# Eleven of the twelve gate pairs multiplied in wide form, with their seven PSUM banks copied to SBUF

**Trace summary.** One profiled execution on the slowest core, in us unless ns is written; L12 is line 12 of the kernel. 1 busy time (PEld: TensorE's weight loads), 2 busy tenths in 40 slices (PEclk: granted clock), 3 DMA queues, 4 the chain that ended last, 5 costly groups with the idle time before them and its releaser, 6 DMA issues.

```text
span 2770.3 us, 41204 instructions
## 1 busy us (share of the span) xinstructions
PE 2765.0 (100%) x14822; PEld 2401.9 (87%) x14822; DVE 2112.8 (76%) x3539; ACT 1279.6 (46%) x1735; POOL 428.1 (15%) x579
## 2 busy tenths in 40 slices
PE   9999999999999999999999999999999999999999
PEld 7888888888889999888889988888888888888888
DVE  7776777677777877444468988888888888888884
ACT  5444443444333334333345555555555554555554
POOL 1022154324400000000100111111101111110112
PEclk9999999999999999999999999999999999999999
DMA  5464585666535555444455665666656666666667
GB/s 177 149 179 107 168 201 126 186 185 128 112 119 159 169 171 181 138 142 144 144 167 142 148 141 140 137 137 145 136 139 137 142 140 135 143 136 139 138 144 164
DMA packets 187447, 410.98 MB, mean 148 GB/s; under 512 B 22288, under 2 KB 50320, under 8 KB 186128
## 3 DMA queue, kind: packets, MB, share of 16 engines
q1 hardware_dynamic: 120240, 283.90, 33.5%
q0 software_dynamic: 67040, 124.82, 24.6%
HBM read 347.81 MB, written 112.72 MB: 166 GB/s over the span
## 4 chain that ended last, share of the span: by engine, by line
PE 98%; DVE 1%; DMA 0%; SPq 0%; ACT 0%; issue 0%; DVEq 0%
PE bank L2336 17%; PE bank L2049 12%; PE bank L2051 12%; PE bank L2050 12%; PE bank L2342 9%; PE bank L2433 6%; PE bank L2432 6%; PE bank L2436 6%; PE bank L2289 3%; PE bank L2290 3%; PE bank L2291 3%; PE bank L2397 2%; PE bank L2399 2%; PE bank L2398 2%; PE bank L2123 1%; DMA w_raw<-wstream 0%
## 5 line engine op out<-in xcount | busy, mean ns | idle before, releaser
L1002 ACT ACTIVATE w_hi<-w_two 128x896 fp32r<-128x896 f32 (+1 forms) x528 | 433.1, 838 | 448.7 <-DVE w_two L1794 406.4
L1801 DVE TENSOR_TENSOR w_lo<-w_two,w_hi 128x896 fp32r<-128x896 f32 (+1 forms) x528 | 496.9, 953 | 87.5 <-ACT w_hi L1002 87.4
L2336 PE MATMUL bank<-v_parts,w_hi 128*128 128x512 f32 x2072 | 503.8, 391 | 0.0
L2336 PEld LDWEIGHTS bank<-v_parts,w_hi 128*128 128x128 f32 x2072 | 379.6, 188 | 72.7
L2049 PE MATMUL bank<-u_hi,w_hi 128*128 128x512 f32 x1000 | 393.9, 394 | 0.2 <-DVE w_lo L1170 0.2
L2051 PE MATMUL bank<-u_hi,w_lo 128*128 128x512 f32 x1000 | 389.6, 390 | 0.0
L2050 PE MATMUL bank<-u_lo,w_hi 128*128 128x512 f32 x1000 | 389.4, 389 | 0.0
L696 POOL DMA_DIRECT2D out_t<-stage x168 | 142.6, 850 | 1158.5 <-ACT stage L1074 1122.6
L1170 DVE TENSOR_TENSOR w_lo<-w_raw,w_hi 128x1024 fp32r<-128x1024 f32 x189 | 230.4, 1222 | 111.9 <-ACT w_hi L714 109.8
L2342 PEld LDWEIGHTS bank<-v_parts,w_lo 128*128 128x128 f32 x2072 | 268.1, 191 | 11.5
L2342 PE MATMUL bank<-v_parts,w_lo 128*128 128x256 f32 x2072 | 271.7, 283 | 0.0
(11 more groups left out here) (310 smaller groups left out, 5244.2 us busy)
## 6 DMA issues: line engine op xcount, KB each, us to landing
w_two<-wslots SPq DMA_DIRECT2D x504, 256.0 KB, 2.7
w_raw<-wstream SPq DMA_DIRECT2D x189, 512.0 KB, 3.5
out_t<-stage POOLq DMA_DIRECT2D x168, 256.0 KB, 4.7
sums_scratch<-wfirst POOLq DMA_DIRECT2D x72, 448.0 KB, 5.8
g_raw<-sums_scratch SPq DMA_DIRECT2D x48, 448.0 KB, 3.3
g_raw<-wgates SPq DMA_DIRECT2D x48, 256.0 KB, 3.0
w_two<-sums_scratch SPq DMA_DIRECT2D x24, 448.0 KB, 3.2
sums_scratch<-sums_scratch POOLq DMA_DIRECT2D x72, 128.0 KB, 4.4
```

Source lines behind the costliest of these rows:

```text
L1002: act.activation(w4_hi[ring][:, 0:width], w4_raw[ring][:, 0:width], ACT.Copy).then_inc(w4_hi_ready, 1)
L1801: dve.tensor_tensor(w4_lo[ring][:, 0:width], w4_raw[ring][:, 0:width], w4_hi[ring][:, 0:width].bitcast(F32), ALU.subtract).then_inc(w4_rea ...
L2336: return nc.tensor.matmul(bank[j].rearrange("p (a c) -> p a c", a=2), w4_hi[ring][:, w * P:(w + 1) * P], both, start=kp == 0, stop=kp == K ...
```

**Timings so far.**

| | before |
|---|---|
| time, median of 3 | 2772.21 us (2771.5 to 2772.53) |
| the profiled execution's own time | 2771.78 us |
| its span in the trace | 2770.3 us |
| PE / DVE / ACT busy, share of the span | 100% / 76% / 46% |
| share of the chain of waits that ended last: PE | 98% |
| lines 2289, 2290 and 2291 (the gate pairs' matmuls) in that chain | 3% each |
| TensorE clock granted | 1.00 throughout |

**Computes.**

```python
u = rmsnorm(h, g_mix[layer])
proj = u @ w_in[layer]
sb_q, sb_k, sb_v, hg_q, hg_f, hg_i, hg_og, gate_a, gate_b = jnp.split(proj, splits, axis=-1)
...
m = jax.nn.sigmoid(gate_a) * (y_a @ p_a[layer]) + jax.nn.sigmoid(gate_b) * (y_b @ p_b[layer])
h = h + m @ w_o[layer]
```

**Patch.** Pairs 0 to 10 (WIDE_PAIRS = 11) take the wide form: 7 matmuls of 512 columns and 7 of 256 per slot in place of 21 of 256. Each product has a bank of its own, seven of the eight, and the banks rotate by one from pair to pair. ACT copies the seven banks of a finished pair to SBUF (g_parts): the first three in the pair's last slot ahead of that slot's rounding, the other four behind it. A bank is given to the next pair when its copy is done, one bank at a time. DVE then adds the two halves of the copies (one operation of 3 x 256 columns, one of 4 x 256) and does the pair's remaining sums from SBUF over the slots 0 to 3 of the next pair. Pair 11 keeps the narrow form.

```diff
+WIDE_PAIRS = GATE_PAIRS - 1
+SPLIT = 4
+GATE_STEPS = 7
...
-    def gate_bank(k):
-        return 4 * ((k + 1) % 2)
+    def gate_banks(k):
+        return [(2 - k + j) % 8 for j in range(7)]
+    def gate_copies(k):
+        return 7 * min(k, WIDE_PAIRS) + max(k - WIDE_PAIRS, 0)
...
             def gate_p1(k):
                 act.wait_ge(unit_done, gate_unit(k))
-                if k > 0:
-                    act.wait_ge(tile_out, 2 + TILES_G + GATE_TILES + 2 * k)
-                act.activation(gg_sum[:, 0:HALF], bank[gate_bank(k)][:, 0:HALF], ACT.Copy).then_inc(p1_ready, 1)
+                act.activation(gg_sum[:, 0:HALF], bank[gate_banks(k)[0]][:, 0:HALF], ACT.Copy).then_inc(p1_ready, 1)
+
+            def gate_copy(k, c0, c1):
+                if c0 == 0:
+                    act.wait_ge(gate_step, GATE_STEPS * k)
+                for c, b in list(enumerate(gate_banks(k)))[c0:c1]:
+                    if c < 6:
+                        act.wait_ge(early_done, 6 * k + c + 1)
+                    else:
+                        act.wait_ge(unit_done, gate_unit(k))
+                    act.activation(g_parts.rearrange("p (a x) -> p a x", a=2)[:, :, 2 * c * SEQ + HALF:2 * c * SEQ + SEQ],
+                                   bank[b].rearrange("p (a c) -> p a c", a=2), ACT.Copy).then_inc(p1_ready, 1)
 
             for j in range(PAIR_SLOTS):
-                if j > 0 and j % KP == 0:
-                    gate_p1(j // KP - 1)
                 if j == 0:
                     gate_hi(1)
+                last = j % KP == KP - 1 and j // KP < WIDE_PAIRS
+                if last:
+                    gate_copy(j // KP, 0, EARLY)
                 if j + 2 < PAIR_SLOTS:
                     gate_hi(j + 2)
                 else:
                     if j + 2 == PAIR_SLOTS:
                         act.wait_ge(w_ready, START2)
                     split_ahead(START_P, 0, 0, j)
+                if last:
+                    gate_copy(j // KP, EARLY, 7)
...
+            def wide_early(k):
+
+                dve.wait_ge(p1_ready, gate_copies(k) + EARLY)
+                dve.tensor_tensor(gate_high(0, EARLY), gate_high(0, EARLY), gate_low(0, EARLY),
+                                  ALU.add).then_inc(gate_step, 1)
+
+            def wide_late(k):
+
+                dve.wait_ge(p1_ready, gate_copies(k) + 7)
+                dve.tensor_tensor(gate_high(EARLY, 7 - EARLY), gate_high(EARLY, 7 - EARLY), gate_low(EARLY, 7 - EARLY),
+                                  ALU.add).then_inc(gate_step, 1)
+
+            def wide_step(k):
+
+                dve.wait_ge(gate_step, GATE_STEPS * k + 1)
+                dve.tensor_tensor(gate_low(0), gate_high(1), gate_high(0), ALU.subtract).then_inc(gate_step, 1)
+
+            def wide_pair(k, q):
+
+                done, stores = GATE_STEPS * k, 16 * ((GATE_TILES + 2 * k) // 2)
+                two = lambda t: t.rearrange("p (a c) -> p a c", a=2)
+                if q == 1:
+                    dve.wait_ge(gate_step, done + 3)
+                    dve.tensor_tensor(gate_low(1), gate_low(0), gate_high(2), ALU.subtract).then_inc(gate_step, 1)
+                    dve.scalar_tensor_tensor(out=gate_high(1), in0=gate_high(4), scalar=-1.0, in1=gate_low(0),
+                                             op0=ALU.mult, op1=ALU.subtract).then_inc(gate_step, 1)
+                    dve.wait_ge(gate_stored[1], stores)
+                    dve.wait_ge(gate_step, done + 4)
+                    dve.tensor_tensor(two(g_out[1][:, :]), gate_low(1).unsqueeze(1).broadcast_to((P, 2, HALF)),
+                                      gate_high(3, 2), ALU.add).then_inc(gate_step, 1)
+                if q == 2:
+                    dve.wait_ge(gate_stored[0], stores)
+                    dve.wait_ge(gate_step, done + 5)
+                    dve.tensor_tensor(two(g_out[0][:, :]), gate_high(5, 2), gate_high(0, 2),
+                                      ALU.add).then_inc(gate_step, 1)
+                if q > 1:
+                    dve.wait_ge(gate_step, done + (7, 6)[q - 2])
+                    dve.tensor_tensor(g_out[q - 2][:, :], g_out[q - 2][:, :], r_tok[:, :],
                                       ALU.mult).then_inc(tile_out, 1)
 
...
+                k, q = j // KP - 1, j % KP
+                if k >= 0 and q == 0:
+                    wide_early(k)
+                    gate_sums(j + 3)
+                    wide_late(k)
                 if j + 2 < PAIR_SLOTS:
                     gate_lo(j + 2)
                 else:
                     split_lo(START_P + j + 2, (j + 2) % WSLOTS)
-                if j + 3 < PAIR_SLOTS and j % 2 == 0:
+                if k >= 0 and q == 0:
+                    wide_step(k)
+                if j + 3 < PAIR_SLOTS and j % 2 == 0 and not (k >= 0 and q == 0):
                     gate_sums(j + 3)
-                if j >= KP and j % KP < 5:
-                    gate_pair(j // KP - 1, j % KP)
+                if k >= 0 and 0 < q < 4:
+                    wide_pair(k, q)
...
-                b0 = gate_bank(k)
-                if kp == 0:
-                    if k == 0:
-                        pe.wait_ge(ms_ready, 3 * HEADS)
-                    else:
-                        pe.wait_ge(tile_out, 2 + TILES_G + GATE_TILES + 2 * (k - 1))
-                if k == 0:
-                    pe.wait_ge(t_kp_ready, kp + 1)
+                b = gate_banks(k)
                 pe.wait_ge(w_ready, n + 1)
                 even, odd = 2 * kp * SEQ, (2 * kp + 1) * SEQ
-                for w, x, b, half in PRODUCTS:
-                    out = bank[b0 + b][:, half * HALF:(half + 1) * HALF]
+                for w, x, i, half in PRODUCTS:
+                    if kp == 0 and half == 0:
+                        pe.wait_ge(p1_ready, gate_copies(k - 1) + i)
+                    out = bank[b[i]][:, half * HALF:(half + 1) * HALF]
...
+            def gate_highs(j, i0, i1):
+                k, kp = divmod(j, KP)
+                for i in range(i0, i1):
+                    w, x = WIDE_PRODUCTS[i]
+                    if kp == 0 and k == 0 and i == 6:
+                        pe.wait_ge(tile_out, 2 + TILES_G + GATE_TILES - 1)
+                    if kp == 0 and k == 1 and i == 0:
+                        pe.wait_ge(tile_out, 2 + TILES_G + GATE_TILES)
+                    if kp == 0 and k > 0:
+                        pe.wait_ge(p1_ready, gate_copies(k - 1) + i)
+                    ins = nc.tensor.matmul(bank[gate_banks(k)[i]].rearrange("p (a c) -> p a c", a=2),
+                                           blocks(g_hi[j % PLACES], w), gate_moving(kp, x), start=kp == 0,
+                                           stop=kp == KP - 1, skip_group_check=True)
+                    if kp == KP - 1 and i < 6:
+                        ins.then_inc(early_done, 1)
+                return ins
+            def gate_lows(j, i0, i1):
+                k, kp = divmod(j, KP)
+                for i in range(i0, i1):
+                    w, x = WIDE_PRODUCTS[i]
+                    ins = nc.tensor.matmul(bank[gate_banks(k)[i]][:, 0:HALF], blocks(g_lo[j % PLACES], w),
+                                           gate_moving(kp, x)[:, 0, :], start=False, stop=False, skip_group_check=True)
+                return ins
+            def gate_wide(j):
+                k, kp = divmod(j, KP)
+                n = START_P + j
+                if j == 0:
+                    pe.wait_ge(ms_ready, 3 * HEADS)
+                if k == 0:
+                    pe.wait_ge(t_kp_ready, kp + 1)
+                pe.wait_ge(w_hi_ready, n + 1)
+                if kp == 0:
+                    gate_highs(j, 0, SPLIT)
+                    pe.wait_ge(w_ready, n + 1)
+                    gate_lows(j, 0, SPLIT)
+                    gate_highs(j, SPLIT, 7)
+                    ins = gate_lows(j, SPLIT, 7)
+                elif kp == KP - 1:
+                    pe.wait_ge(w_ready, n + 1)
+                    gate_lows(j, 0, EARLY)
+                    gate_highs(j, 0, EARLY)
+                    gate_lows(j, EARLY, 7)
+                    ins = gate_highs(j, EARLY, 7)
+                elif kp % 2 == 0:
+                    gate_highs(j, 0, 7)
+                    pe.wait_ge(w_ready, n + 1)
+                    ins = gate_lows(j, 0, 7)
+                else:
+                    pe.wait_ge(w_ready, n + 1)
+                    gate_lows(j, 0, 7)
+                    ins = gate_highs(j, 0, 7)
+                return ins
             for j in range(PAIR_SLOTS):
-                gate_slot(j)
+                if j // KP < WIDE_PAIRS:
+                    gate_wide(j).then_inc(unit_done, 1)
+                else:
+                    gate_slot(j)
```

More of the change, by code:

```diff
@@ L183, in build_program @@
     R4 = R3 + KT * T
-    u_hi = sb("u_hi", KT * SEQ, R1, F32R)
-    u_lo = sb("u_lo", KT * SEQ, R1 + KT * T, F32R)
+    u_both = sb("u_both", 2 * KT * SEQ, R1, F32R)
+    u_hi, u_lo = u_both[:, 0:KT * SEQ], u_both[:, KT * SEQ:2 * KT * SEQ]
     m_hi = sb("m_hi", KT * SEQ, R1, F32R)
@@ L229, in build_program @@
```

(46 more changed lines are left out.)

**Outcome.** Run time stayed within half a per cent, up by 0.2%.

The changed kernel takes 2777.7 us (median of 16 runs, 2775.74 to 2778.79) against 2772.02 us for the kernel before in the same runs: a ratio of 1.002, 95% interval 1.0014 to 1.0026. It is 5.7 us slower. The profiled execution took 2777.25 us, with a span of 2775.8 us.

A forecast was written before the change was run, and what follows sets the result against it. PE was taken to bound the gate stage. Wide slots gain 7.2 us, ten changes of pairs lose about 9 us, so 2 us slower: 2774 us, with 2765 to 2785 us 8 times in 10.

The forecast's parts named there:

- likeliest outcome: Whole kernel: a time within 0.2% of the kernel before, chance 0.41; faster by more 0.24, slower by more 0.35.
- A fed wide slot gains 0.08 us: Gate stage: a wide slot takes 2.435 us against 2.52 us narrow, so 88 slots gain 7.2 us.
- PE waits about 0.5 us for the sixth copied bank: New pair's first slot, last high product: PE wants the bank at about 4.3 us, copies end about 4.8 us in.
- one low part comes 0.4 us late: After a change of pairs: DVE runs without a pause for some five slots, making one low part 0.4 us late.
- The two losses: Each change between wide pairs: about 0.5 us waiting for a copied bank and 0.4 us for a late low part.
- the forecast's fast end: Whole kernel: 2765 us if ACT's copies keep ahead of PE.
- DVE would be busy for 18.0 of 19.5 us, over 90%: Per wide pair: 15.8 us of DVE work before, plus sums over halves of 0.96 and 1.22 us.
- Ten changes between wide pairs then lose about 9 us, against 7.2 us gained: 2 us slower: Gate stage total: waits at ten changes outweigh the wide slots' gain, about 0.1% slower on the whole.
- the forecast's slow end: DVE doesn't catch up, late low parts delay raw-buffer reloads, each change of pairs costs 2 us: about 2785 us.

**Why the prediction was right in its mechanism and short in its sum.**

The main cause: the wide slots bring what they should, and the change of pairs takes it back, because DVE's queue and ACT's queue both have more to do there than the time of a few slots. A wide pair without waits takes 19.50 us against 20.16 us for a narrow one, 7.3 us less in eleven pairs. With its waits it took 20.40 us. With ACT's last copies halved and DVE's two sums over halves cut to one bank each, on the unchanged order, a pair took 19.51 us and the kernel 2766.55 us, 11.2 us less than the change; with the copies halved alone it took 2776.89 us.

The forecast was 2774 us, and its likeliest outcome a time within 0.2% of the kernel before. The measured 2777.7 us is 0.20% slower, with an interval of 0.14 to 0.26%, so that it lies on that border.

- *A fed wide slot gains 0.08 us, 7.2 us in all.* Right: 19.51 us for the eight slots of a pair where nothing waited.
- *PE waits about 0.5 us for the sixth copied bank, and one low part comes 0.4 us late.* Right in place and nearly in size: 0.59 us for copies and 0.32 us for the low part of slot kp=5, the sixth of a pair's eight. Ten such changes lost 9.1 us; 9 us had been forecast. That the sum fits better than its two terms is luck: one was 0.09 us too small, the other 0.08 us too large.
- *The two losses were added as if each could be had back by itself.* That sum gives the right pair, but not the right reason. Halving the last copies took away all of the 0.59 us and left the pair at 20.40 us: low parts were then waited for by that much longer. So the forecast's fast end, 2765 us if ACT's copies keep ahead of PE, doesn't hold on that condition alone: the kernel took 2776.89 us. With DVE's order alone changed (the sum over the last four copies behind the next low part, the output sums two slots later) a pair took 20.09 us and the kernel 2773.24 us.
- *DVE would be busy for 18.0 of 19.5 us, over 90%.* Too high: 174.63 of 207.70 us, 84%; per pair that is 17.4 us instead of 18.0, in a pair of 20.6 us on the mean. It held PE up all the same, because its work comes in a row of 12 us without a pause behind each change of pairs, while its idle time lies elsewhere in the pair.
- *The step that fell short: "Ten changes between wide pairs then lose about 9 us, against 7.2 us gained: 2 us slower".* It counted only the ten regular changes. The narrow pair 11 behind the eleventh took 1.3 us more than before. Of these, 1.05 us are a wait ahead of its third slot (the first matmul 0.95 us late, the next 0.10): a narrow slot starts with the low part in hand, which a wide slot of that place puts behind its seven high products. The other 0.2 us are a longer wait at the stage's end. And two regular changes lost 1.1 us more each, since raw weights landed late; there the change of pairs cost 2.0 us, as the forecast's slow end had it for every change. Together that is the 3.5 us between the forecast 2 us and the 5.5 us of the two traces.

The narrow pair, in PE's timeline of the changed kernel (its third slot starts at 1066.73 us):

```profile
1065.66 0.28 PE L2363 MATMUL bank<-t_both,g_lo 128*128 128x256 f32 x1
1066.73 0.38 PE L2361 MATMUL bank<-u_both,g_hi 128*128 128x256 f32 x1 [0.79 <-DVE g_lo L1652]
```

ACT at one of the two disturbed changes, to pair 3, which starts at 895.08 us:

```profile
892.98 0.95 ACT L933 ACTIVATE g_hi<-g_raw 128x896 fp32r<-128x896 f32 x1 [1.86 <-DMA g_raw<-sums_scratch]
893.84 1.55 ACT L947 ACTIVATE g_parts<-bank 128x512 f32<-128x512 f32 x3
896.08 0.95 ACT L933 ACTIVATE g_hi<-g_raw 128x896 fp32r<-128x896 f32 x1 [0.69 <-DVE g_raw L1648]
896.94 2.04 ACT L947 ACTIVATE g_parts<-bank 128x512 f32<-128x512 f32 x4
```

A load that landed late delays a rounding, that delays DVE's weight sums, and the next rounding waits for these with the last four copies queued behind it; PE waits 1.1 us longer. Why the load was late stays open. It was issued at 887.57 us, with the store of a gate tile and another load in the next 1.6 us; the three took 5.4, 5.2 and 5.0 us. That they are issued so close doesn't explain it by itself: ahead of pair 7 the same three, at the same distances (from 971.65 us), took 3.5, 3.9 and 3.5 us.

The Trainium skill, "VectorE: DVE Perf Modes", in the section on the TRN2 errata, gives (N+151)/0.96 ns for a float32 tensor_tensor of N columns. Worked out from it, the estimate for 768 and 1024 columns is 957 and 1224 ns; the trace of the changed kernel agrees, with means of 952 and 1219 ns. The Trainium skill, "Perfetto Trace Analysis", in the section Identifying the Most-Contended Engine, calls the occupancy of VectorE a fair measure of how close it is to its roofline. Here DVE at 84%, beside ACT's copies, already held PE up: with its order of work alone changed a pair took 20.09 us instead of 20.40, so in this stage the order of the queue counts as well as its share.

**What to carry to other kernels.**

When a faster form of the inner work needs more work on other engines at a boundary, compare that work with the time until its results, and those queued behind it, are wanted, not with the mean share of the engine: 84% busy was enough to lose all of the gain. Two waits in one period may cover each other; take away both before pricing either, and expect a third behind them. Put queued work that nobody waits for behind the work that the bottleneck wants next: moving DVE's sum over the last copies behind the next low part, and its output sums two slots later, gave back 4.5 of 5.7 us, of which about 1.1 us came with one late load less.

**What the runs showed of the hardware that wasn't expected.**

DVE's sum over halves took the same from SBUF alone as with one operand in PSUM: 0.952 and 1.219 us for 768 and 1024 columns in the changed kernel against 0.96 and 1.22 us in the feed-forward stage of the kernel before. The time of a load of raw weights, from its issue to its landing, had nearly the same median in the gate stage before and after (3.2 and 3.3 us). From 853 us on its longest went from 4.5 to 5.4 us, but one of 5.3 us stood in the kernel before too, in pair 0. The kernel with both the copies and DVE's sums cut had one of 5.5 us, and lost 0.7 and 0.8 us at two of its changes: the late loads don't go away with DVE's work.
